# Experts ranked by token count with 64 slots for the two smallest, and down weights loaded two tiles at a time

## What was changed

Expert 0 stays first. The other seven are ranked by token count on VectorE; the rank decides at which position p = 1 to 7 an expert is worked, and positions 1 and 7 (`SMALL`) get the two smallest, with 64 slots: tiles 0 and 2 and no third turn in `down`. SyncE reads the chosen experts from SBUF and forms the addresses of the weight loads from registers. Position 1 is now gathered by indirect DMA too. The down weights come as pairs of tiles, 8192 bytes a partition, in a ring of four pairs.

```diff
-DSLOTS = 7
-GATHERS = ((0, 2), (2, 5), (5, 8))
+DSLOTS = 4
+GATHERS = ((0, 1), (1, 4), (4, 8))
+SMALL = (1, 7)
+SMALL_CAP = 64
...
+        def tiles(n, g):
+            return (0, 2) if n == 0 and g // 2 in SMALL else (0, 1, 2)
...
+            def read_experts():
+                for p in range(1, E):
+                    expert[p] = sp.value_load(chosen_expert[0:1, p:p + 1], min_val=1, max_val=E - 1)
+
+            def chosen_rows(src, p, i, n):
+                at = sp.snap(expert[p] * n + i, min_val=n, max_val=E * n - 1)
+                return src[bass.ds(at, 1)].rearrange("u p n -> (u p) n")
+
             def load_d(n, v):
-                sp.dma_start(w2t[(TILES * n + v) % DSLOTS], u2[v]).then_inc(in_d[(TILES * n + v) % DSLOTS], 16)
+                p, i = divmod(v, NB)
+                src = chosen_rows(u2, p, i, NB) if p else u2[v]
+                sp.dma_start(w2t[(PAIRED * n + v) % DSLOTS], src).then_inc(in_d[(PAIRED * n + v) % DSLOTS], 16)
...
             def refill_down(n, pair):
-                for v in (2 * pair + DSLOTS, 2 * pair + 1 + DSLOTS):
-                    if v < TILES:
-                        sp.wait_ge(m_d, NB * E * n + pair + 1)
-                        load_d(n, v)
+                if pair + DSLOTS < PAIRED:
+                    sp.wait_ge(m_d, PAIRED * n + pair + 1)
+                    load_d(n, pair + DSLOTS)
...
             sp.wait_ge(flag_done, 1)
             over = sp.value_load(flag[0:1, 0:1], min_val=0, max_val=1)
+            read_experts()
             first_refills()
...
-                    for t in range(3):
+                    for t in tiles(n, g):
...
-                for turn in range(3):
+                for turn in range(2 if n == 0 and e in SMALL else 3):
...
+            step(V.scalar_tensor_tensor(key, old4[:, 2, :], float(E), con(FIRST_KEY, n=E), ALU.mult, ALU.add))
+            step(V.tensor_tensor(less, across(key), key.unsqueeze(2).broadcast_to([P, E, E]), ALU.is_lt))
+            step(V.reduce_sum(rank, less, AX.X))
+            step(V.tensor_tensor(perm, across(rank), con(RANKS, n=E).unsqueeze(2).broadcast_to([P, E, E]), ALU.is_equal))
+            V.tensor_tensor(less, perm.rearrange("p a e -> p e a"), across(iota8), ALU.mult)
+            for a in range(4):
+                ins = V.tensor_tensor(moved[:, a], perm, across(old4[:, a, :]), ALU.mult)
+            step(ins)
+            V.reduce_sum(place, less, AX.X)
+            step(V.reduce_sum(new4, moved, AX.X))
+            V.tensor_copy(chosen_expert[0:1, :], new4[0:1, 3, :])
+            step(V.tensor_tensor(new4[:, 2, :], new4[:, 2, :], con(CAPS, n=E), ALU.subtract))
+            step(V.reduce_max(rt[:, 6, 2:3], new4[:, 2, :], AX.X))
+            step(V.tensor_scalar(rt[:, 6, 3:4], rt[:, 6, 2:3], 0.0, None, ALU.is_gt))
             V.tensor_copy(flag[0:1, 0:1], rt[0:1, 6, 3:4]).then_inc(flag_done, 1)
...
-    o["moe2"] = np.ascontiguousarray(w2).reshape(TILES * P, D)
+    o["moe2"] = np.ascontiguousarray(w2.reshape(PAIRED, 2, P, D).transpose(0, 2, 1, 3)).reshape(PAIRED * P, 2 * D)
...
-    nc = bacc.Bacc("TRN2", target_bir_lowering=False, num_devices=1)
+    nc = bacc.Bacc("TRN2", target_bir_lowering=False, num_devices=1, dynamic_dma_scratch_size=8192)
```

More of the change, by code:

```diff
@@ L37 @@
 UNITS = STAGES * KD
-TILES = STAGES * NB
+PAIRED = E * NB
 USLOTS = 9
-DSLOTS = 7
-GATHERS = ((0, 2), (2, 5), (5, 8))
+DSLOTS = 4
+GATHERS = ((0, 1), (1, 4), (4, 8))
+SMALL = (1, 7)
+SMALL_CAP = 64
+ORDER = [7] + [SMALL.index(p) if p in SMALL else len(SMALL) + [q for q in range(1, E) if q not in SMALL].index(p) for p in range(1, E)]
 VECS = {}
@@ L58 @@
 TOK, QUARTER, SIDE, EVEN, ODD, SPARE6, SPARE7 = [PICK + 32 + i for i in (0, 2, 3, 4, 5, 6, 7)]
-NCONST = PICK + 40
+RANKS, FIRST_KEY, SHORT, CAPS = [PICK + 40 + E * i for i in range(4)]
+ROWS_LAST = PICK + 40 + 4 * E
+NCONST = ROWS_LAST + P
 YROWS = 2 * T + 1 + P // 4 + P // 2
@@ L75, in constants @@
     c[:, ROWS:ROWS + P] = np.concatenate([np.arange(32), np.arange(64, 96), np.arange(32, 64), np.arange(32, 64)])
+    c[:, ROWS_LAST:ROWS_LAST + P] = np.concatenate([np.arange(32), np.arange(64, 96), np.arange(32), np.arange(64, 96)])
+    c[:, RANKS:RANKS + E] = ORDER
+    c[:, FIRST_KEY:FIRST_KEY + E] = [100000.0] + list(range(1, E))
+    c[:, SHORT:SHORT + E] = [32.0 * (p in SMALL) for p in range(E)]
+    c[:, CAPS:CAPS + E] = [SMALL_CAP if p in SMALL else SLOTS for p in range(E)]
     c[:, MEANS + 8] = 1.0 / D
@@ L111, in hybrid_rglru_rwkv7_mlstm_moe @@
         REG = RS * D
-        W = sb("W", [P, 3 * REG])
+        W = sb("W", [P, 3 * REG + D])
         RA, RB, RC = 0, REG, 2 * REG
@@ L266, in hybrid_rglru_rwkv7_mlstm_moe @@
         at1 = UN * USLOTS
-        w2t = [W[:, at1 + D * i:at1 + D * (i + 1)] for i in range(DSLOTS)]
-        at1 += D * DSLOTS
+        w2t = [W[:, at1 + 2 * D * i:at1 + 2 * D * (i + 1)] for i in range(DSLOTS)]
+        at1 += 2 * D * DSLOTS
         ye = W[:, at1:at1 + D]
@@ L272, in hybrid_rglru_rwkv7_mlstm_moe @@
         parts = dmat[:, 0, 0:T]
-        assert at1 + D + 128 <= 3 * REG
+        assert at1 + D + 128 <= 3 * REG + D
         LAST = UNITS - KD
@@ L284, in hybrid_rglru_rwkv7_mlstm_moe @@
         gidx = sb("gidx", [P, 24], U32)
+        chosen_expert = sb("chosen_expert", [1, E], I32)
+        srt = hidT[:, :, :, :].rearrange("p b t n -> p (b t n)")
+        old4, new4 = [srt[:, i:i + 32].rearrange("p (a e) -> p a e", a=4) for i in (0, 32)]
+        key, rank, place = [srt[:, i:i + 8] for i in (64, 72, 80)]
+        less, perm = [srt[:, i:i + 64].rearrange("p (a e) -> p a e", a=8) for i in (96, 160)]
+        moved = srt[:, 256:512].rearrange("p (a b e) -> p a b e", a=4, b=8)
+        chosen = srt[:, 512:544].rearrange("p (c k e) -> p c k e", c=CH, k=2)
         sidx = idx
@@ L292, in hybrid_rglru_rwkv7_mlstm_moe @@
         in_x, in_con, in_late = sem("in_x"), sem("in_con"), sem("in_late")
-        in_d = [sem(f"in_d{i}") for i in range(DSLOTS)]
+        in_d = [sem(f"in_d{i}") for i in range(7)]
         in_win = in_d[0:7]
@@ L338, in hybrid_rglru_rwkv7_mlstm_moe @@
         wrt_done, parts_out, ms_out = sem("wrt_done"), sem("parts_out"), sem("ms_out")
-        lg_done, tk_done, tk_out, rt_exp_in, rt_exp, sel_done, pos_done, pos_out, slots_done, flag_done = [sem(n) for n in
-            ("lg_done", "tk_done", "tk_out", "rt_exp_in", "rt_exp", "sel_done", "pos_done", "pos_out", "slots_done", "flag_done")]
+        lg_done, tk_done, tk_out, rt_exp_in, rt_exp, sel_done, pos_done, count_out, slots_done, flag_done = [sem(n) for n in
+            ("lg_done", "tk_done", "tk_out", "rt_exp_in", "rt_exp", "sel_done", "pos_done", "count_out", "slots_done", "flag_done")]
         count_done = sem("count_done")
@@ L362, in sgs, with hids, yts, gins @@
             return 0 if n == 0 else 4 * n - 3
+        def tiles(n, g):
+            return (0, 2) if n == 0 and g // 2 in SMALL else (0, 1, 2)
+        def hids(n, g):
+            return sum(len(tiles(m, i)) for m in range(n) for i in range(STAGES)) + sum(len(tiles(n, i)) for i in range(g))
+        def yts(n):
+            return 0 if n == 0 else (E + 1) * n - 1
+        def gins(e):
+            return sum(16 * len(tiles(0, 2 * i)) for i in range(1, e + 1))
+        def sents(e):
+            return sum(16 if i in SMALL else 32 for i in range(e))
         SQ = {"mix0": 0, "ffn0": 1, "mix1": 2, "ffn1": 3, "final": 4}
@@ L455, in _ @@
             u2 = A["moe2"].rearrange("(u p) n -> u p n", p=P)
+            expert = {}
+            def read_experts():
[4 more added lines that the diff above has]
+                return src[bass.ds(at, 1)].rearrange("u p n -> (u p) n")
             def load_u(n, u):
-                sp.dma_start(w13[(UNITS * n + u) % USLOTS], u13[u].rearrange("p (w q n) -> p w q n", w=2, q=4)).then_inc(in_u[(UNITS * n + u) % USLOTS], 16)
+                p, i = divmod(u, 2 * KD)
+                src = chosen_rows(u13, p, i, 2 * KD) if p else u13[u]
+                sp.dma_start(w13[(UNITS * n + u) % USLOTS], src.rearrange("p (w q n) -> p w q n", w=2, q=4)).then_inc(in_u[(UNITS * n + u) % USLOTS], 16)
             def load_d(n, v):
-                sp.dma_start(w2t[(TILES * n + v) % DSLOTS], u2[v]).then_inc(in_d[(TILES * n + v) % DSLOTS], 16)
+                p, i = divmod(v, NB)
+                src = chosen_rows(u2, p, i, NB) if p else u2[v]
+                sp.dma_start(w2t[(PAIRED * n + v) % DSLOTS], src).then_inc(in_d[(PAIRED * n + v) % DSLOTS], 16)
             def refill_unit(n, u):
@@ L569, in gather @@
             def gather(e):
-                if e > 2:
-                    pool.wait_ge(xg_done, XG0 + e - 2)
-                for b in range(3):
+                if e > 1:
+                    pool.wait_ge(xg_done, XG0 + e - 1)
+                for b in tiles(0, 2 * e):
                     nc.gpsimd.indirect_dma_start(landed[:, T * b:T * (b + 1)], None, x_rows.rearrange("r (i n) -> (r i) n", i=4),
@@ L580, in _ @@
             pool.wait_ge(ix_done, IX0 + 1)
```

(142 more changed lines are left out.)

## What the kernel has to compute

```python
def swiglu(x, w1, w3, w2):
    return (jax.nn.silu(x @ w1) * (x @ w3)) @ w2      # 1024 -> 2816 -> 1024

logits = (xt @ w_router).astype(jnp.float32)          # 256 x 8
top_logit, top_idx = lax.top_k(logits, 2)
gates = jax.nn.softmax(top_logit, axis=-1)
# each expert e: yb = swiglu(its tokens, w1[e], w3[e], w2[e])
# out[token] += gate * yb; then x + out, and the final rms_norm
```

## Where the time went without the edit

| | before |
|---|---|
| time, median of 3 runs | 1242.67 us |
| span of the profiled execution | 1240.2 us |
| TensorE busy | 1219.8 us (98%) |
| weight loads of TensorE busy | 1036.7 us (84%) |
| VectorE, ScalarE, GpSimd busy | 285.8, 165.0, 53.4 us |
| chain of waits: TensorE's share | 98% |
| moved by DMA | 359.52 MB, mean 290 GB/s |

### One profiled run, no edit

How to read it: one execution, slowest core, us unless ns; L and a number is a source line. 1 busy time by engine, 2 the same in 40 slices (tenths; PEclk the granted TensorE clock), 3 DMA queues, 4 the chain that set the end, 5 groups by cost and what they waited for, 6 DMA issues and landing times.

```text
span 1240.2 us, 27160 instructions
## 1 busy us (share of the span) xinstructions
PE 1219.8 (98%) x12707; PEld 1036.7 (84%) x12707; DVE 285.8 (23%) x634; ACT 165.0 (13%) x346; POOL 53.4 (4%) x58
## 2 busy tenths in 40 slices
PE   7999999999999999999999999999999999999997
PEld 6889888888888889854488889888888888898884
DVE  5748344000000484332101100110111011001104
ACT  4416211000000135241000000000000000000001
POOL 0012000100000000001000000000000000000000
PEclk9999899999999999999999999999999999999999
DMA  9600095564100735479999999999999999999955
GB/s 347 262 1 3 3 370 189 173 235 170 51 1 17 316 136 221 187 291 382 407 420 419 410 419 418 412 416 421 415 415 415 416 416 414 412 419 411 389 190 189
DMA packets 78088, 359.52 MB, mean 290 GB/s; under 512 B 6568, under 2 KB 16304, under 8 KB 61328
## 3 DMA queue, kind: packets, MB, share of 16 engines
q1 hardware_dynamic: 74288, 347.18, 70.3%
q0 software_dynamic: 3232, 10.36, 2.2%
q10 hardware_dynamic: 448, 0.17, 0.1%
HBM read 350.72 MB, written 6.96 MB: 288 GB/s over the span
## 4 chain that ended last, share of the span: by engine, by line
PE 98%; DVE 1%; DMA 0%; ACT 0%; issue 0%; DVEq 0%; SPq 0%
PE ps L599 97%; DMA W<-in_l_w_in 0%; PE ps L661 0%; DVE xn L2063 0%; PE ps L989 0%; ACT S L1514 0%; DVE W L1715 0%; DVE S L1907 0%; ACT S L1297 0%; PE ps L1025 0%; DVE xn L1991 0%; DVE W L1996 0%; DVEq L102 0%; ACT S L1352 0%; SPq L402 0%
## 5 line engine op out<-in xcount | busy, mean ns | idle before, releaser
L599 PE MATMUL ps<-W,S 128*32 128x352 f32 (+3 forms) x9008 | 701.0, 468 | 1.1 <-DVE W L1996 0.9
L599 PEld LDWEIGHTS ps<-W,S 128*32 128x32 f32 (+1 forms) x9008 | 584.6, 111 | 115.1 <-issue 42.7
L599 PE MATMUL ps<-xn,W 128*128 128x256 f32 (+1 forms) x1392 | 307.7, 380 | 0.0
L599 PEld LDWEIGHTS ps<-xn,W 128*128 128x128 f32 (+1 forms) x1392 | 263.1, 190 | 39.9 <-issue 3.3
L2006 DVE TENSOR_TENSOR S<-S,ps 128x352 f32<-128x352 f32 x48 | 25.0, 521 | 582.5 <-ACT S L1458 578.8
L599 PE MATMUL ps<-S,W 128*128 128x256 f32 (+2 forms) x648 | 140.7, 375 | 6.7 <-DMA W<-in_l_w_in 6.7
L599 PEld LDWEIGHTS ps<-S,W 128*128 128x128 f32 (+2 forms) x648 | 117.3, 192 | 23.2 <-issue 7.7
L1458 ACT ACTIVATE S<-ps 128x352 f32<-128x352 f32 x48 | 20.5, 462 | 597.0 <-PE ps L599 593.2
L599 PE MATMUL ps<-W 64*64 64x64 f32 (+1 forms) x1296 | 52.0, 229 | 1.7 <-DVE W L1715 1.5
L1777 DVE TENSOR_TENSOR S<-S,ps 128x256 f32<-128x256 f32 x20 | 8.4, 421 | 194.6 <-ACT S L1368 194.6
L599 PEld LDWEIGHTS ps<-W 64*64 64x64 f32 (+1 forms) x1296 | 49.2, 142 | 3.4 <-DVE W L1715 2.1
(11 more groups left out here) (277 smaller groups left out, 400.8 us busy)
## 6 DMA issues: line engine op xcount, KB each, us to landing
W<-in_moe SPq DMA_DIRECT2D x128, 1408.0 KB
W<-in_moe SPq DMA_DIRECT2D x176, 512.0 KB
W<-in_l_ffn_w SPq DMA_DIRECT2D x12, 2048.0 KB
W<-in_l_ffn_w SPq DMA_DIRECT2D x6, 1536.0 KB
W<-in_l_w_in SPq DMA_DIRECT2D x4, 2048.0 KB
W<-in_l_w_out SPq DMA_DIRECT2D x2, 4096.0 KB, 20.2
W<-in_l_w_in SPq DMA_DIRECT2D x2, 4096.0 KB, 15.2
W<-in_l_w_in SPq DMA_DIRECT2D x2, 1024.0 KB
```

The lines of the kernel that those rows point to most:

```text
L599: return nc.tensor.matmul(o, l, r, start=start, stop=stop, **kw)
```

## On the chip

Run time went down by 2.5%.

The changed kernel takes 1210.03 us (median of 4 runs, 1208.78 to 1213.87) against 1242.51 us in the same comparison: ratio 0.9747, 95% interval 0.9733 to 0.9761, 32.5 us less. The forecast was 1209 us.

A forecast was written before the change was run, and what follows sets the result against it. TensorE and DMA both full before; afterwards the loads set the end: last weights at 1197 to 1200 us plus a last down pair and about 11 us, near 1212; with longer rows and ranking weighed, 1209 us, between 1190 and 1228.

The forecast's parts named there:

- The size of the removal: Expert stage, TensorE: dropping the third 32-slot tile from two of eight experts removes 29 us each, 57 us for both.
- The landing of the last weights: End of the expert loads: 265 MB from 560 us on at 416 GB/s take 637 us, landing near 1197 to 1200 us.
- The tail behind: After the last weights: a last down pair, then eviction, scatter, norm and output, about 11 us.
- the DMA share is 1.00 to 1.01, so the loads have no spare rate: Expert stage before the change: the weight loads, at about 416 GB/s, were taken to be full, like TensorE.
- Longer rows may win a few us: Down weight loads: longer rows for the down tiles may save a few us.
- Ranking may cost 4 us: Ahead of the refills: ranking the experts in some twenty short VectorE steps may add 4 us.
- TensorE is ahead from the first small expert on, and eats the ring's lead: Expert stage: TensorE outruns the loads from the first small expert, uses up the ring's lead, and the loads set the end.
- The way to lose: A small expert holds over 64 tokens, so the whole second pass runs: 8 x 85 us more, near 1890 us; called unlikely.

## Afterwards

### Why the prediction came out, and which steps of it missed

**The main cause.** The two experts with 64 slots took 58 us of matmuls off TensorE, which set the end before; but the weight bytes did not change, so the loads became the limit, and 32.5 us were left. Both numbers are measured. With half of the down bytes from position 1 on left out and all else kept, the kernel took 1183.3 us, 58.0 below the 1241.3 of the kernel before. With seven experts instead of two at 64 slots it took 1201.7 us: some 145 to 155 us of further matmuls removed (an estimate, five times half of 58 or five times the 31 us of the tile at position 1) gave 8. The 27 us between 1210.0 and 1183.3 are the price of the loads. The traces hold them nearly in full: TensorE waits 21.1 us for expert weights in the changed kernel and 0.2 with half of the down bytes, and its `down` matmuls (512 and 256 wide) are busy for 242.4 us against 234.8.

**The size of the removal was right.** It was put at 57 us, from the busy times of the matmul groups. The kernel without the load limit measured 58.0.

**The landing of the last weights was forecast 3 to 6 us late, and luck had a part in that.** It was put at 1197 to 1200 us, from 265 MB at a steady 416 GB/s from 560 us on; in the trace 264.1 MB were moved by 1194.4 us, when the last weights landed, which is 416 GB/s on average. But the rate was not steady: 421 GB/s on average up to 1150 us and 354 after it, and the two errors evened out. At the end the last down pairs wait for a slot of the ring of four, and the chain of waits has loads of 12.3 and 7.7 us with 2 us of matmuls between. Whether another order of the last loads would win that time was not tried. The tail behind was put at a last pair and about 11 us, and measured 2 and 11.

**The step that missed: "the DMA share is 1.00 to 1.01, so the loads have no spare rate".** The forecast took 416 GB/s for the ceiling. It was TensorE's pace. In the kernel before with nothing but the paired loads, the share is also 1.01 at 418 GB/s, TensorE never waits for weights, the loads land 8.7 us after their issue, and the time does not move (ratio 1.0001). In the changed kernel the share is the same 1.01, but the loads land after 24 us and run at 422 to 423 GB/s. The miss was small: with rows of 4096 bytes, as the kernel before has them, the loads reached 418 GB/s when they were the limit (in transfers of pairs), so most of the spare rate came with the longer rows. The Trainium skill's page "Perfetto Trace Analysis", section "Identifying the Most-Contended Engine", wants DMA judged by HBM utilization and not by occupancy, which 16 engines make misleading. On occupancy these runs agree: a share of 1.01 stands beside no wait with the paired loads alone and beside 111 us of waits with seven small experts. The rate alone did not tell the cases apart either: 418 GB/s stands beside no wait with the paired loads alone and beside 24.3 us of waits in the changed kernel with rows of 4096 bytes.

**"Longer rows may win a few us" was right.** With each pair loaded as two rows of 4096 bytes a partition, and the rest of the change kept, it took 1215.6 us at 418 GB/s: about 5 us more. The Trainium skill's page "Perfetto Trace Analysis", section "DMA Optimizations", says that batching small transfers into larger ones, as from 2 KB to 4 or 8 KB, can improve throughput dramatically; rows of 8 KB in place of 4 KB gave 1% here.

**"Ranking may cost 4 us" was too much, but it is not nothing.** The flag that SyncE reads first was written 5.2 us after the start of the 8-column matmuls that count the tokens, against 2.6 us before. TensorE's first `up` no longer waits for it and starts at 536.7 us, ahead of the flag at 537.5 us. SyncE does wait, and reads seven experts more: its first refill went out at 542.6 us, 1.2 us after TensorE was done with the first unit (541.4 us), and with half of the down bytes 2.8 us after it; in the kernel before it was 0.1 us (543.95 after 543.89 us). SyncE's wait for the flag, 7.5 us against 3.4 before, overstates the ranking, as SyncE also had fewer loads to issue ahead of it: the paired loads alone make it 5.1. How much of the delay reached the end of the kernel, no run shows.

**"TensorE is ahead from the first small expert on, and eats the ring's lead" holds.** Its waits for weights come about position 1 (9.1 us, all before 760 us) and position 7 (12.0 us, after 1000 us). So the second small expert is worth little: with 64 slots at position 7 alone the kernel took 1215.3 us, 26 us below the kernel before, and the tile at position 1, which costs TensorE 31 us, adds 5 to 6.

**The way to lose did not occur:** a small expert with more than 64 tokens would have put the time near 1890 us by the forecast's own estimate; no run tried it.

### What to carry to other kernels

Where two limits lie within a few per cent of each other, price a cut on both: here 58 us off TensorE were worth 32, and one of the two cuts alone 26. A full DMA share or a refill that waits for the consumer does not say who sets the pace; the time from issue to landing does (9 us where TensorE set it, 24 us where the loads did), and so does a run with fewer bytes. Longer rows paid about 5 us once the loads were the limit (1215.6 us without them, 1210.0 with them), and nothing before (1241.9 against 1242.3 us).

### What the runs showed of the hardware

The ceiling of the loads in this stage is 422 to 423 GB/s with rows of 8192 bytes in the down pairs and 418 to 419 with rows of 4096. The Trainium skill's page "DMA: Bandwidth & Descriptors", section "Where 436 GB/s comes from", puts the fabric's ceiling at 435 GB/s and has the HBM side, about 358 GB/s, bind between HBM and SBUF. On the one core of this kernel the rate stayed 3% below the first and was well above the second.

The busy time of TensorE's weight loads is no measure of work in this kernel: between 800 and 880 us it was 71.6 us in the profiled execution of the kernel before and 34.2 us in that of the kernel before with the paired loads alone, at 1056 and 1058 matmul records and the same time of the kernel. What made the difference was not tried.

In two stretches in which TensorE waits for weights its granted clock is 0.91 of the full 2.4 GHz: from 680 to 700 us in the changed kernel (busy for 16.0 of 20 us), and from 800 to 880 us with seven small experts (61.0 of 80 us). From 660 to 680 us of the changed kernel, with 16.6 of 20 us busy, it was still 1.00. In the first two the loads ran on at 419 and 423 GB/s.
